# Every gathered table row from the second sixteen on asked for as two halves

## The chip, the cores and the metric

The kernel runs on the 8 cores of one Trainium2 chip. Each core works on 128 of the 1024 tokens, and no core waits for another. The time is that of the slowest core in device microseconds. The profile is of one execution, taken on the core that was slowest in it (core 7).

## The reference

One layer of a decoder trunk, in float32, on x of 1024 tokens by 1024 channels:

```python
h = rmsnorm(x, norm1_g)
x = x + hybrid_mixer(h, ...)            # attention, two convolutions, one output projection
h = rmsnorm(x, norm2_g)
x = x + peer(h, peer_wq, peer_keys, peer_u, peer_v)

def peer(xc):                           # 128 x 128 experts of one neuron each
    q = (xc @ wq).reshape(T, 8, 2, 128)
    sub = einsum("thcd,hcnd->thcn", q, keys)
    s_top, i_top = top_k(sub, 16)       # 16 best of 128 keys, twice
    cand = s_top[:, :, 0, :, None] + s_top[:, :, 1, None, :]
    sel_s, sel_i = top_k(cand, 16)      # 16 best of 256 sums
    eid = i1 * 128 + i2                 # expert of each token, head and rank
    g = softmax(sel_s)
    act = gelu(einsum("thkd,td->thk", u_tab[eid], xc))
    return einsum("thk,thkd->td", g * act, v_tab[eid])
```

Each token takes 8 heads times 16 experts, and each expert is a row of u_tab (1024 floats) and a row of v_tab (1024 floats).

## The kernel before

The two expert tables stand side by side in memory, as one table of 16384 rows of 2048 floats (8 KB): the first 4 KB are the row of u, the last 4 KB the row of v. A core's 128 tokens are two pieces of 64. The 8 heads are taken in 4 pairs, so that 128 partitions hold 64 tokens times 2 heads. A piece then has 4 pairs times 16 ranks, 64 slots, and the kernel 128 slots, numbered g = 0 to 127. A slot needs one indirect DMA, issued by GpSimd, that gathers 128 rows of 8 KB, one for each partition, 1 MB in all.

What is done for slot g, in this order:

- VectorE's `dot` (L1390) multiplies the first half of the gathered rows (u) with the token's h, and sums: one number for each partition. It counts up `dotted`.
- ScalarE (L1044, L1046, L1049) makes the Gelu of it, scales it by the gate and writes it as a diagonal matrix.
- TensorE's `expert_sum` (L862) multiplies the second half of the rows (v) with that diagonal into the sum, in two matmuls that the profile shows as four. It counts up `summed`.
- GpSimd's `next_gather` asks for slot g + 8.

The rows lie in a ring of 8 buffers of 8 KB for each partition (`RING`), and 2 more (`FIRST`) that only slots 0 and 1 use; `rows_at(g)` names the buffer. A buffer is asked for again when its slot's sum is done (L635, `pool.wait_ge(summed, ...)`). One semaphore for each buffer (`gathered`) is counted up by 16 as a gather lands. The last slot alone, g = 127, is gathered as two halves of 4 KB (L639), one behind the other, with two tables of numbers (`last_halves`, made by VectorE at L1378 and L1379) and a semaphore of its own for the second half.

All engines run through one written order. A prologue does the mixer of the first piece, the keys and values of all tokens, and the first choice of experts. Then a loop over the 128 slots does, for each, `dot`, the steps that a list has put into the slot (the mixer of the second piece in slots 10 to 54, and for each pair the choosing of its 16 experts, done before its first row is to be asked for) and `sum`. GpSimd does little else in that loop: the gathers, and the two inverse roots of the second piece's norms. The constant `DMA_SCRATCH = 1024` is the number of bytes of each partition that hold the descriptors of GpSimd's DMAs.

Of the kernel before, what the change touches and what calls it, by code (L numbers as in the profile page):

```python
# [18 lines left out]
F32, F32R, BF16, I32, U32 = mybir.dt.float32, mybir.dt.float32r, mybir.dt.bfloat16, mybir.dt.int32, mybir.dt.uint32  # L19

CORES = 8
P = 128
SEQ = 1024
D = 1024
TT = SEQ // P
KT = D // P
PIECES = 2
# [21 lines left out]
PAIRS = PH // 2  # L49
TOPK = 16  # L50
SLOTS = PAIRS * TOPK
# [11 lines left out]
RING = 8  # L63

FIRST = 2
# [167 lines left out]
def rows_at(g):  # L233

    if g < FIRST:
        return RING + g, 1
    return (g - FIRST) % RING, (g - FIRST) // RING + 1
# [21 lines left out]
def build(nc, a, table, out):  # L259
    mem = Memory(nc, DMA_SCRATCH + 128, nc.sbuf_usable_end)  # L260
# [8 lines left out]
    rows = places[0:2] + places[4:6] + places[2:8:4] + places[3:8:4]  # L269
# [81 lines left out]
    chosen = mem.sb("chosen", [P, 2, TOPK])  # L351
    gate_sum = mem.sb("gate_sum", [P, 1])
    expert = mem.sb("expert", [P, PIECES * SLOTS], U32)
    last_halves = mem.sb("last_halves", [P, 2], U32)
    gate, act_in = mem.sb("gate", [P, PIECES * SLOTS]), mem.sb("act_in", [P, SLOTS])
    act_out = mem.sb("act_out", [P, SLOTS])
    diag = [mem.sb(f"diag{i}", [P, T]) for i in range(DIAGS)]
# [16 lines left out]
    with ExitStack() as ctx:  # L374
# [55 lines left out]
        seeded, exp_asked, exp_ready, expert_ready, topped = (  # L430
            sem("seeded"), sem("exp_asked"), sem("exp_ready"), sem("expert_ready"), sem("topped"))
        gathered = [sem(f"gathered{i}") for i in range(RING + FIRST)]
        last_gathered, halves_ready = sem("last_gathered"), sem("halves_ready")
        dotted, gate_ready, diag_ready, summed = sem("dotted"), sem("gate_ready"), sem("diag_ready"), sem("summed")
        out_kept, stored = [sem(f"out_kept{i}") for i in range(2)], sem("stored")
        dve_step, act_step = sem("dve_step"), sem("act_step")
# [148 lines left out]
        @block.gpsimd  # L585
        def _(pool):

            pool.memset(minus_half[:], -0.5).then_inc(made, 1)
            pool.iota(iota_i[:], pattern=[[1, HALF]], base=0, channel_multiplier=0).then_inc(made, 1)
            pool.memset(ident[:], 0.0).then_inc(made, 1)  # L590
            pool.memset(ident_dup[:], 0.0).then_inc(made, 1)
            pool.memset(same_group[:], 0.0).then_inc(made, 1)
            pool.memset(ones[:], 1.0).then_inc(made, 1)
            pool.wait_ge(made, 6)
            pool.tensor_copy(iota[:], iota_i[:]).then_inc(made, 1)
            pool.affine_select(out=ident[:], in_=ident[:], compare_op=ALU.not_equal, fill=1.0, base=0,
                               pattern=[[-1, P]], channel_multiplier=1).then_inc(made, 1)
            for i, base in enumerate((0, T, -T)):
                pool.wait_ge(made, 8 + i)
                pool.affine_select(out=ident_dup[:], in_=ident_dup[:], compare_op=ALU.not_equal, fill=1.0, base=base,  # L600
                                   pattern=[[-1, P]], channel_multiplier=1).then_inc(made, 1)
            pool.wait_ge(made, MADE)
            pool.tensor_copy(ident_b[:], ident[:]).then_inc(pads_made, 1)
            pool.tensor_copy(iota16[:], iota[:, 0:TOPK]).then_inc(pads_made, 1)
            for half in range(P // LN_GROUP):
                at = slice(half * LN_GROUP, (half + 1) * LN_GROUP)
                pool.wait_ge(pads_made, 2 + half)
                pool.memset(same_group[at, at], 1.0 / LN_GROUP).then_inc(pads_made, 1)
            pool.wait_ge(pads_made, 4)
            pool.memset(q_diag[:], 0.0).then_inc(pads_made, 1)  # L610

            def gather(g):
                if g == 0:
                    pool.wait_ge(eight_ready, 1)
                elif g == EIGHT or (g > EIGHT and g % TOPK == 0):

                    pool.wait_ge(expert_ready, g // TOPK + 1)
                if g == 0:

                    pool.wait_ge(*full("query", 0, 0))  # L620
                if g == FIRST:

                    pool.wait_ge(*full("key", TT - 1))
                if g == FIRST + RING // 2:
                    pool.wait_ge(value_half, 1)
                if g == FIRST + RING * 3 // 4:
                    for n in range(VALUES_LAST, TT):
                        pool.wait_ge(*full("value", n))
                last = g - RING
                if last >= FIRST:  # L630

                    pool.wait_ge(summed, last + 1)
                buffer, _ = rows_at(g)
                if g == PIECES * SLOTS - 1:
                    pool.wait_ge(halves_ready, 1)  # L635

                    half_rows = table.rearrange("n (h d) -> (n h) d", h=2)
                    for half, landed in enumerate((gathered[buffer], last_gathered)):
                        pool.indirect_dma_start(rows[buffer][:, half * D:(half + 1) * D], None, half_rows,  # L639
                                                bass.IndirectOffsetOnAxis(ap=last_halves[:, half:half + 1], axis=0)).then_inc(landed, 16)  # L640
                else:
                    pool.indirect_dma_start(rows[buffer][:], None, table,  # L642
                                            bass.IndirectOffsetOnAxis(ap=expert[:, g:g + 1], axis=0)).then_inc(gathered[buffer], 16)

            def inverse_root(of, to=None):

                return pool.tensor_tensor(of if to is None else to, of, minus_half[:].broadcast_to(of.shape), ALU.pow)  # L647

            def token_rms(s):
                pool.wait_ge(tok_asked, s + 1)  # L650
                at = slice(2 * s, 2 * s + 2)
                inverse_root(tok_ms[:, at], tok_r[:, at]).then_inc(tok_root, 1)

            def group_norm(turn):
                pool.wait_ge(asked, turn + 1)
                inverse_root(group_r[:]).then_inc(root, 1)

            def norm2(s):
                pool.wait_ge(rms2_asked, s + 1)
                inverse_root(rms2_r[:, s:s + 1]).then_inc(rms2_root, 1)  # L660

            def first_gathers(first, last):
                for g in range(first, last):
                    gather(g)

            def next_gather(g):
                if RING + FIRST <= g + RING < PIECES * SLOTS:
                    gather(g + RING)

            run({"token_rms": token_rms, "q_sums": lambda: group_norm(norm_turn("q_norm")),  # L670
                 "key_sums": lambda n: group_norm(norm_turn("key_norm", n)), "combine_sums": lambda s: group_norm(norm_turn("combine", s)),
                 "norm2_sum": norm2, "gathers": first_gathers, "dot": lambda g: None, "sum": next_gather, "end": lambda s: None})

        @block.tensor
        def _(pe):
# [180 lines left out]

            def expert_sum(g):
                pe.wait_ge(diag_ready, g + 1)
                if g == PIECES * SLOTS - 1:
                    pe.wait_ge(last_gathered, 16)  # L860
                for half in range(2):
                    last = pe.matmul(sum_place(g // SLOTS, half), diag[g % DIAGS][:],  # L862
                                     rows[rows_at(g)[0]][:, D + half * HALF:D + (half + 1) * HALF], start=False, stop=(g % SLOTS == SLOTS - 1))
                last.then_inc(summed, 1)
# [198 lines left out]
        def _(dve):  # L1063
# [7 lines left out]
            def then(ins):  # L1071

                dve.wait_ge(dve_step, mark(ins))
# [252 lines left out]
            def choose(s, p, part):  # L1326

                i = s * PAIRS + p
# [39 lines left out]
                if part == 5:  # L1368
                    for c in range(2):
                        last = dve.tensor_tensor(pick[:, c], pick[:, c], best_id[:, c].unsqueeze(1).broadcast_to([P, TOPK, TOPK]), ALU.mult)  # L1370
                    then(last)
                    then(dve.tensor_reduce(chosen[:], pick[:], AX.X, ALU.add))
                    some = slice(0 if i else EIGHT, TOPK)
                    dve.scalar_tensor_tensor(expert[:, slots][:, some], chosen[:, 0, some], float(N_KEYS), chosen[:, 1, some],
                                             ALU.mult, ALU.add).then_inc(expert_ready, 1)
                    if i == PIECES * PAIRS - 1:
                        dve.wait_ge(expert_ready, i + 1)
                        then(dve.tensor_scalar(last_halves[:, 0:1], expert[:, PIECES * SLOTS - 1:], 1, None, ALU.logical_shift_left))  # L1378
                        dve.tensor_scalar(last_halves[:, 1:2], last_halves[:, 0:1], 1, None, ALU.bitwise_or).then_inc(halves_ready, 1)  # L1379
                    dve.tensor_scalar(gate[:, slots], sel[:], sel[:, 0:1], None, ALU.subtract).then_inc(exp_asked, 1)  # L1380
                if part == 6:
                    dve.wait_ge(exp_ready, i + 1)
# [78 lines left out]
```

## Time and profile before

| | |
|---|---|
| median of 3 runs | 591.52 us (590.95 to 591.62) |
| the profiled execution | 591.62 us |
| its span, core 7 | 589.6 us |
| spans of the 8 cores | 584.7 to 589.6 us |
| busy share PE, DVE, ACT, POOL | 72%, 56%, 37%, 28% |
| bytes that the core's DMA moved | 172.76 MB, of them 134.23 MB by GpSimd's queue |
| mean over the span | 293 GB/s |

The span is what the profiler saw on the core from its first to its last instruction; the execution took 2.0 us more. The first gather starts at 145.3 us of the span, the last at 564.6 us. PE is TensorE, DVE is VectorE, ACT is ScalarE, POOL is GpSimd, SPq is the queue of SyncE. The DMA share is the mean over the core's 16 DMA engines of the part of the time in which they had a packet in hand. A matmul counts as busy while it is slow as well, so PE's 72% is not a rate: the granted clock is 0.5 of full speed, the lower of its two levels (1.2 GHz), at the end of the kernel.

### The profile page before, as it was taken

What the parts mean: (1) busy time and instruction counts of PE and PEld (TensorE: products, weight loads), DVE (VectorE), ACT (ScalarE), POOL (GpSimd) and SP (SyncE); (2) the same over time, 40 slices, a digit from 0 to 9 for tenths busy, and PEclk for the clock granted to TensorE, in tenths of its full rate; (3) what the DMA queues carried; (4) which work ended last, traced back from release to release, by engine and by line L of the source; (5) the groups of instructions that cost most, each with busy time, mean ns of one, the idle gap of its engine ahead of it and who ended that gap; (6) DMA issues with size and microseconds to landing.
All of it is one profiled execution on the core that took longest, in us unless ns stands there. A gap on an engine that the chain in (4) does not pass through costs nothing.

```text
span 589.6 us, 5587 instructions; the slowest of 8 cores (584.7 to 589.6 us)
## 1 busy us (share of the span) xinstructions
PE 424.7 (72%) x1730; PEld 198.4 (34%) x1730; DVE 328.1 (56%) x801; ACT 216.9 (37%) x554; POOL 166.8 (28%) x166
## 2 busy tenths in 40 slices
PE   2999989989984676859658557656756765665664
PEld 1879678746742232434112102101210210100000
DVE  3786494534574566734665394385457447543443
ACT  4643124323151464744242333324224233422222
POOL 3032110112532233224443333323333323223220
PEclk9999989999999698789797757675765866555556
DMA  7999537340899999999999999999999999999994
GB/s 200 317 335 316 180 91 267 144 125 1 274 326 332 328 339 341 326 340 322 340 330 334 338 331 338 338 319 339 336 328 325 342 341 337 338 326 324 336 335 140
DMA packets 26573, 172.76 MB, mean 293 GB/s; under 512 B 3120, under 2 KB 3248, under 8 KB 8496
## 3 DMA queue, kind: packets, MB, share of 16 engines
q0 software_dynamic: 18576, 134.23, 68.2%
q1 hardware_dynamic: 7968, 38.18, 19.5%
q8 instruction: 14, 0.23, 0.2%
q14 instruction: 15, 0.12, 0.1%
HBM read 171.87 MB, written 0.52 MB: 292 GB/s over the span
## 4 chain that ended last, share of the span: by engine, by line
DMA 48%; PE 31%; DVE 10%; ACT 4%; issue 4%; SPq 1%; POOL 1%; DVEq 0%; ACTq 0%; POOLq 0%
DMA rows<-in_table,expert 41%; PE out_ps L727 8%; PE out_ps L862 6%; DVE rows L1390 4%; PE turn_ps L695 4%; DMA wq_late<-in_wq 3%; DMA w_kv<-in_w_kv 2%; PE wide_ps L727 2%; PE turn_ps L824 2%; DMA wq_pair<-in_wq 2%; PE wide_ps L747 1%; PE turn_ps L764 1%; PE wide_ps L703 1%; ACT diag L1049 1%; ACT act_out L1046 1%
## 5 line engine op out<-in xcount | busy, mean ns | idle before, releaser
L862 PE MATMUL out_ps<-rows,diag 128*64 128x512 f32 x512 | 200.5, 881 | 130.7 <-ACT diag L1049 130.2
L1390 DVE CUSTOM_DVE_ANT_0 rows<-rows,h 128x1024 f32<-128x1024 f32 x128 | 155.8, 1225 | 138.2 <-DMA rows<-in_table,expert 137.3
L642 POOL DMA_INDIRECT rows<-in_table,expert x127 | 135.7, 1068 | 278.9 <-PE out_ps L862 251.8
L862 PEld LDWEIGHTS out_ps<-rows,diag 128*64 128x64 f32 x512 | 34.4, 176 | 264.1 <-ACT diag L1049 257.2
L1044 ACT ACTIVATE act_out<-act_in 128x1 f32<-128x1 f32 x128 | 25.9, 202 | 226.4 <-DVE act_in L1390 223.5
L1049 ACT ACTIVATE diag<-ident_dup,act_out 128x64 f32<-128x64 f32 x128 | 44.7, 349 | 4.2
L1046 ACT ACTIVATE act_out<-act_out,gate 128x1 f32<-128x1 f32 x128 | 37.9, 296 | 4.2
L647 POOL TENSOR_TENSOR group_r<-group_r,minus_half 128x8 f32<-128x8 f32 x11 | 20.0, 1814 | 67.5 <-DVE group_r L1185 67.4
L727 PE MATMUL out_ps<-w_hi,x_hi 128*128 128x512 f32 x40 | 17.2, 429 | 11.1 <-DVE w_kv_lo L1252 11.1
L695 PE MATMUL turn_ps<-own,w_conv 128*128 128x188 f32 (+2 forms) x160 | 23.4, 309 | 0.0
L824 PE MATMUL turn_ps<-wq_pair,h2T 128*64 128x256 f32 x160 | 20.9, 405 | 3.2 <-DMA wq_pair<-in_wq 2.4
L695 PEld LDWEIGHTS turn_ps<-own,w_conv 128*128 128x128 f32 x160 | 22.9, 204 | 0.3 <-issue 0.2
L1336 DVE MAX8 best<-sub 128x8 f32<-128x128 f32 x30 | 7.3, 284 | 20.7 <-ACT sub L1023 20.6
L824 PE MATMUL turn_ps<-wq_late,h2T 128*64 128x256 f32 x96 | 13.9, 427 | 6.1 <-DMA wq_late<-in_wq 6.1
L824 PEld LDWEIGHTS turn_ps<-wq_pair,h2T 128*64 128x64 f32 x160 | 12.7, 150 | 15.7 <-issue 9.0
L727 PE MATMUL out_ps<-w_hi,x_t_lo 128*128 128x512 f32 x40 | 16.6, 414 | 0.0
L727 PE MATMUL out_ps<-w_kv_lo,x_hi 128*128 128x512 f32 x40 | 16.5, 413 | 0.0
L1142 DVE SCALAR_TENSOR_TENSOR conv<-glu,small,conv 128x128 f32<-128x128 f32 x60 | 16.2, 346 | 0.2
L787 PE MATMUL wide_ps<-w_out,mixed 128*64 128x512 f32 x64 | 15.7, 614 | 0.0
L1044 ACT ACT_TABLE_LOAD x12 | 15.4, 1283 | 0.2
L764 PEld LDWEIGHTS turn_ps<-values,probT 128*128 128x128 f32 x96 | 13.2, 214 | 3.3 <-issue 2.2
L764 PE MATMUL turn_ps<-values,probT 128*128 128x128 f32 x96 | 14.0, 303 | 0.0
(209 smaller groups left out, 564.8 us busy)
## 6 DMA issues: line engine op xcount, KB each, us to landing
wq_pair<-in_wq SPq DMA_DIRECT2D x3, 2048.0 KB, 13.5
w_conv<-in_w_conv SPq DMA_DIRECT2D x5, 1024.0 KB, 7.4
w_kv<-in_w_kv SPq DMA_DIRECT2D x8, 512.0 KB, 11.8
x_tok<-in_x_tok SPq DMA_DIRECT2D x8, 512.0 KB, 12.9
w_out<-in_w_out SPq DMA_DIRECT2D x2, 2048.0 KB, 10.9
wq_late<-in_wq SPq DMA_DIRECT2D x2, 2048.0 KB, 14.7
w_q<-in_w_q SPq DMA_DIRECT2D x1, 2048.0 KB, 17.7
rows<-in_table,expert POOLq DMA_INDIRECT x127, 20.1
```

The source lines that it names most:

```text
L642: pool.indirect_dma_start(rows[buffer][:], None, table, bass.IndirectOffsetOnAxis(ap=expert[:, g:g + 1], axis=0)).then_inc(gathered[buffer ...
L647: return pool.tensor_tensor(of if to is None else to, of, minus_half[:].broadcast_to(of.shape), ALU.pow)
L695: last = pe.matmul(place("conv_in", j)[:, i * COLS + first:(i + 1) * COLS], w_conv[j % 2][:, k, i * P:(i + 1) * P], own[:, k, first:], sta ...
L727: last = pe.matmul(place(kind, n)[:, 0:DA], x_part[:, k], w_part[:, c, k], start=(k == 0 and i == 0), stop=(k == KT - 1 and i == 2))
L764: last = pe.matmul(place("outputs", s, h)[:, 0:DV], probT[:, b], values[:, b, h * DV:(h + 1) * DV], start=(b == 0), stop=(b == blocks - 1))
L824: last = pe.matmul(place(*job)[par * T:(par + 1) * T, 0:2 * P], h2T[s][:, k], wq_places[load_of(s, p)][:, k, par * 2 * P:(par + 1) * 2 * P ...
L862: last = pe.matmul(sum_place(g // SLOTS, half), diag[g % DIAGS][:], rows[rows_at(g)[0]][:, D + half * HALF:D + (half + 1) * HALF], start=F ...
L1044: then(act.activation(at, act_in[:, g % SLOTS:g % SLOTS + 1], ACT.Gelu))
L1046: then(act.activation(at, at, ACT.Copy, scale=gate[:, g:g + 1]))
L1049: act.activation(diag[g % DIAGS][:], ident_dup[:, 0:T], ACT.Copy, scale=at).then_inc(diag_ready, 1)
L1142: ins = dve.scalar_tensor_tensor(into[:, ct], x, weights[:, ct, j:j + 1], into[:, ct], ALU.mult, ALU.add)
L1390: dve.tensor_tensor_reduce(out=row[:, 0:D], in0=row[:, 0:D], in1=h2[g // SLOTS][:], scale=1.0, scalar=0.0, op0=ALU.mult, op1=ALU.add, accu ...
```

## The change

Slots 0 to 15 are gathered as before. From slot 16 on each slot has two indirect DMAs of 128 times 4 KB: the first half (u) of slot g + 8 is issued when the dot of slot g is done, the second (v) when its sum is. VectorE makes the numbers of the half rows for each sixteen slots but the first, the number doubled, and the number doubled plus one. The second halves have ten semaphores of their own, for which TensorE's sum waits.

```diff
-    last_halves = mem.sb("last_halves", [P, 2], U32)
+    halves = mem.sb("halves", [P, 2, PIECES * SLOTS], U32)
...
-        last_gathered, halves_ready = sem("last_gathered"), sem("halves_ready")
+        halves_ready = sem("halves_ready")
+        gathered_v = [sem(f"gathered_v{i}") for i in range(RING + FIRST)]
...
                 buffer, _ = rows_at(g)
-                if g == PIECES * SLOTS - 1:
-                    pool.wait_ge(halves_ready, 1)
-
-                    half_rows = table.rearrange("n (h d) -> (n h) d", h=2)
-                    for half, landed in enumerate((gathered[buffer], last_gathered)):
-                        pool.indirect_dma_start(rows[buffer][:, half * D:(half + 1) * D], None, half_rows,
-                                                bass.IndirectOffsetOnAxis(ap=last_halves[:, half:half + 1], axis=0)).then_inc(landed, 16)
-                else:
-                    pool.indirect_dma_start(rows[buffer][:], None, table,
-                                            bass.IndirectOffsetOnAxis(ap=expert[:, g:g + 1], axis=0)).then_inc(gathered[buffer], 16)
+                pool.indirect_dma_start(rows[buffer][:], None, table,
+                                        bass.IndirectOffsetOnAxis(ap=expert[:, g:g + 1], axis=0)).then_inc(gathered[buffer], 16)
+
+            def half_row(g, half):
+
+                if g % TOPK == 0:
+                    pool.wait_ge(halves_ready, g // TOPK)
+                buffer, _ = rows_at(g)
+                landed = (gathered, gathered_v)[half][buffer]
+                pool.indirect_dma_start(rows[buffer][:, half * D:(half + 1) * D], None, table.rearrange("n (h d) -> (n h) d", h=2),
+                                        bass.IndirectOffsetOnAxis(ap=halves[:, half, g:g + 1], axis=0)).then_inc(landed, 16)
...
-            def next_gather(g):
+            def next_gather(g, half):
+
                 if RING + FIRST <= g + RING < PIECES * SLOTS:
-                    gather(g + RING)
+                    if g + RING < TOPK:
+                        if half:
+                            gather(g + RING)
+                        return
+                    pool.wait_ge(summed if half else dotted, g + 1)
+                    half_row(g + RING, half)
...
-                 "norm2_sum": norm2, "gathers": first_gathers, "dot": lambda g: None, "sum": next_gather, "end": lambda s: None})
+                 "norm2_sum": norm2, "gathers": first_gathers, "dot": lambda g: next_gather(g, 0), "sum": lambda g: next_gather(g, 1), "end": lambda s: None})
...
             def expert_sum(g):
                 pe.wait_ge(diag_ready, g + 1)
-                if g == PIECES * SLOTS - 1:
-                    pe.wait_ge(last_gathered, 16)
+                if g >= TOPK:
+                    buffer, loads = rows_at(g)
+                    pe.wait_ge(gathered_v[buffer], 16 * (loads - sum(rows_at(i)[0] == buffer for i in range(TOPK))))
...
-                    if i == PIECES * PAIRS - 1:
+                    if i:
                         dve.wait_ge(expert_ready, i + 1)
-                        then(dve.tensor_scalar(last_halves[:, 0:1], expert[:, PIECES * SLOTS - 1:], 1, None, ALU.logical_shift_left))
-                        dve.tensor_scalar(last_halves[:, 1:2], last_halves[:, 0:1], 1, None, ALU.bitwise_or).then_inc(halves_ready, 1)
+                        then(dve.tensor_scalar(halves[:, 0, slots], expert[:, slots], 1, None, ALU.logical_shift_left))
+                        dve.tensor_scalar(halves[:, 1, slots], halves[:, 0, slots], 1, None, ALU.bitwise_or).then_inc(halves_ready, 1)
```

GpSimd's program around slot 16, before. The rows are instructions in their order; rows2 to rows7 are buffers of the ring, and behind each stand the semaphores that it waits for.

```order
L642 DMA rows2_54<-in_table,expert_139 128x2048 [waits summed]
L642 DMA rows6_58<-in_table,expert_139 128x2048 [waits summed]
L642 DMA rows3_55<-in_table,expert_139 128x2048 [waits summed,expert_ready]
L642 DMA rows7_59<-in_table,expert_139 128x2048 [waits summed]
L642 DMA rows0_52<-in_table,expert_139 128x2048 [waits summed]
```

The same place in the changed program:

```order
L635 DMA rows2_54<-in_table,expert_139 128x2048 [waits summed]
L635 DMA rows6_58<-in_table,expert_139 128x2048 [waits summed]
L644 DMA rows3_55<-in_table,halves_140 128x1024 [waits halves_ready,dotted]
L644 DMA rows3_55<-in_table,halves_140 128x1024 [waits halves_ready,summed]
L644 DMA rows7_59<-in_table,halves_140 128x1024 [waits dotted]
L644 DMA rows7_59<-in_table,halves_140 128x1024 [waits summed]
L644 DMA rows0_52<-in_table,halves_140 128x1024 [waits dotted]
```

Slot 16 is the first with two DMAs (128x1024 is half a row), and from there GpSimd's program alternates between a wait for a dot and a wait for a sum. It is 275 instructions long where it was 164, by 111 more DMAs.

The end of GpSimd's program, before:

```order
L642 DMA rows1_53<-in_table,expert_139 128x2048 [waits summed]
L642 DMA rows4_56<-in_table,expert_139 128x2048 [waits summed]
L642 DMA rows5_57<-in_table,expert_139 128x2048 [waits summed]
L642 DMA rows2_54<-in_table,expert_139 128x2048 [waits summed]
L639 DMA rows6_58<-in_table,last_halves_140 128x1024 [waits halves_ready,summed]
L639 DMA rows6_58<-in_table,last_halves_140 128x1024
```

And in the changed program:

```order
L644 DMA rows5_57<-in_table,halves_140 128x1024 [waits dotted]
L644 DMA rows5_57<-in_table,halves_140 128x1024 [waits summed]
L644 DMA rows2_54<-in_table,halves_140 128x1024 [waits dotted]
L644 DMA rows2_54<-in_table,halves_140 128x1024 [waits summed]
L644 DMA rows6_58<-in_table,halves_140 128x1024 [waits dotted]
L644 DMA rows6_58<-in_table,halves_140 128x1024 [waits summed]
```

Slot 127 (buffer rows6) was in two halves already, both asked for at once behind a sum; now its first half stands behind a dot, and slot 126 (rows2) is in halves too. TensorE's program has as many instructions as before and in the same order.

## Rows read from the trace of the kernel before

**Rows 1.** The page: DMA share in tenths and GB/s, in 40 slices of 14.7 us.
```profile
DMA  7999537340899999999999999999999999999994
GB/s 200 317 335 316 180 91 267 144 125 1 274 326 332 328 339 341 326 340 322 340 330 334 338 331 338 338 319 339 336 328 325 342 341 337 338 326 324 336 335 140
```

**Rows 2.** The page: costliest groups: busy, mean ns | idle before, what ended it.
```profile
L862 PE MATMUL out_ps<-rows,diag 128*64 128x512 f32 x512 | 200.5, 881 | 130.7 <-ACT diag L1049 130.2
L1390 DVE CUSTOM_DVE_ANT_0 rows<-rows,h 128x1024 f32<-128x1024 f32 x128 | 155.8, 1225 | 138.2 <-DMA rows<-in_table,expert 137.3
L642 POOL DMA_INDIRECT rows<-in_table,expert x127 | 135.7, 1068 | 278.9 <-PE out_ps L862 251.8
```

**Rows 3.** The page: the chain that ended last, shares of the span.
```profile
DMA 48%; PE 31%; DVE 10%; ACT 4%; issue 4%; SPq 1%; POOL 1%; DVEq 0%; ACTq 0%; POOLq 0%
```

**Rows 4.** Busy time by stretch: PE, PEld, DVE, ACT, POOL, clock, DMA share, GB/s.
```profile
300.00:330.00 30.00, 20.00 (x88) 6.37 (x88) 15.84 (x30) 12.18 (x37) 11.94 (x11) 0.89 0.99 335
530.00:560.00 30.00, 18.29 (x38) 2.65 (x36) 11.84 (x20) 7.71 (x28) 8.56 (x10) 0.50 0.99 328
```

**Rows 5.** GpSimd's gathers, line 642: durations, time from issue to landing.
```profile
L642 POOL DMA_INDIRECT rows<-in_table,expert x127: 936/944/1954, 145.3 to 559.9; - x127
DMA to landing us min/median/max: 7.2/20.1/23.9
```

**Rows 6.** One slot in order of time: start, duration, engine, [idle before <-releaser].
```profile
555.15 1.23 DVE L1390 CUSTOM_DVE_ANT_0 rows<-rows,h 128x1024 f32<-128x1024 f32 x1 [2.10 <-DMA rows<-in_table,expert]
...
556.99 0.35 ACT L1049 ACTIVATE diag<-ident_dup,act_out 128x64 f32<-128x64 f32 x1
557.38 0.30 PEld L862 LDWEIGHTS out_ps<-rows,diag 128*64 128x64 f32 x4 [3.04 <-ACT diag L1049]
557.39 1.98 PE L862 MATMUL out_ps<-rows,diag 128*64 128x512 f32 x4 [1.36 <-ACT diag L1049]
...
559.88 0.94 POOL L642 DMA_INDIRECT rows<-in_table,expert  x1 [2.40 <-PE out_ps L862]
```

**Rows 7.** DMA packets by queue from 300 to 560 us: packets, MB, share.
```profile
DMA packets 12032, 86.78 MB, mean 334 GB/s; under 512 B 1348, under 2 KB 1348, under 8 KB 1476
...
q0 software_dynamic: 11862, 86.40, 98.8%
q1 hardware_dynamic: 160, 0.26, 0.3%
```

**Rows 8.** The same from 20 to 50 us, SyncE's loads alone.
```profile
DMA packets 2236, 9.95 MB, mean 332 GB/s; under 512 B 228, under 2 KB 356, under 8 KB 1850
...
q1 hardware_dynamic: 2234, 9.93, 99.8%
```

**Rows 9.** The same from 5 to 20 us, SyncE's loads alone.
```profile
DMA packets 2127, 4.32 MB, mean 288 GB/s; under 512 B 144, under 2 KB 144, under 8 KB 2127
...
q1 hardware_dynamic: 2127, 4.32, 98.4%
```

**Rows 10.** The same from 575 to 579 us, where slot 127's halves are moved.
```profile
DMA packets 275, 1.34 MB, mean 336 GB/s; under 512 B 32, under 2 KB 32, under 8 KB 190
...
q0 software_dynamic: 275, 1.34, 94.4%
```

**Rows 11.** What the halved last slot takes on its engines.
```profile
L639 POOL DMA_INDIRECT rows<-in_table,last_halves x2: 936/1199/1462, 563.4 to 564.6; - x2
L1378 DVE TENSOR_SCALAR last_halves<-expert x1: 153/153/153, 503.8 to 503.8; 128x1 uint32<-128x1 uint32 x1
```

**Rows 12.** GpSimd in order of time around its longest wait.
```profile
253.00 0.95 POOL L642 DMA_INDIRECT rows<-in_table,expert  x1 [0.27 <-issue]
255.59 0.94 POOL L642 DMA_INDIRECT rows<-in_table,expert  x1 [1.65 <-PE out_ps L862]
266.70 0.94 POOL L642 DMA_INDIRECT rows<-in_table,expert  x1 [10.17 <-PE out_ps L862]
```

**Rows 13.** The end of the kernel: the chain, start and duration.
```profile
559.88 19.88 DMA rows<-in_table,expert
...
579.79 1.23 DVE rows L1390
...
582.02 3.70 PE out_ps L862 x8
```

## The prediction

> **What bounds the kernel now.** I read the slices of the page first. From the twelfth on the DMA share is a 9 in every slice but the last and the rate stays at 319 to 342 GB/s, whatever the other engines do [rows 1]. The costliest groups then tell who waits for whom: VectorE's dot idles 137.3 us for gathered rows, TensorE's sum idles for the diagonals that the dot leads to, and GpSimd's gathers idle for sums [rows 2]. So it is a circle, gather, dot, sum, gather; what limits a circle is the part that never idles. The busy times of two stretches say which: in 30 us VectorE works 12 to 16 us, GpSimd 9 to 12, TensorE 18 to 20, the DMA engines 99% [rows 4]. A gather takes 20.1 us from issue to landing [rows 5] where a slot's 1.049 MB take 1.049 / 335 = 3.13 us. 6.4 gathers are therefore in flight, of 8 buffers. The chain of waits has only 48% DMA in it [rows 3], which would mislead alone: its 31% PE include the prologue.
>
> The ask for the next row stands behind the sum, and that costs a buffer some 4.7 us, from the start of the dot at 555.15 to the ask at 559.88 [rows 6]. This is the time that the change shortens, for one half. It is time of a buffer, not of the DMA engines: with 6.4 gathers queued they have their next packet. At most the idle 1% could come back, and since the packets of a window are only counted to 98.8 + 0.3% in the longest one [rows 7], that is 0.009 x 420 us = 3.8 us at the very best.
>
> **What is removed.** The wait for the sum ahead of the first half. Nothing is late because of it. I cost its removal at 0, with the bound of -3.8 us above.
>
> **What is added on GpSimd.** 111 DMAs. One takes 944 ns in the median [rows 5], the mean is 1068 [rows 2], and 0.27 us lie between two that follow at once [rows 12]. A slot then needs 2 x (1.07 + 0.27) = 2.7 us of GpSimd, in a slot of 3.13 us. That is hidden, but with 14% to spare where there were 57%. Within a slot: the first half's issue runs beside the sum, which ends some 3 us behind the dot's end [rows 6], the second one's behind it. Behind GpSimd's new wait for the dot stand only its next gather and the two inverse roots of the second piece, which come after the same dot on VectorE anyway. Cost 0, and the rival below has the other end.
>
> **What is added on VectorE.** Two instructions for each of 7 sixteens where there were two in all, so 12 more. The nearest row is 153 ns for 128x1 [rows 11]; 12 x 0.153 = 1.8 us over 370 us on an engine that idles 137.3 us for DMA [rows 2]. Cost 0; if all of it lay bare, 1.8 us.
>
> **What is added on TensorE.** A wait for the second half. The halves are queued one behind the other, so v lands half a slot, 1.6 us, behind u. The dot takes 1.23 us and the diagonal is ready 557.39 - 555.15 = 2.2 us after the dot's start [rows 6]. The wait is over before it is reached. Cost 0; at worst v's lag shows once, at the end, 1 us.
>
> **What is added in the DMA queues.** This is the resource that never idles, so here every nanosecond counts. A gather of 1 MB is 128 packets of 8 KB and 16 small ones that count the semaphore: 144. As two halves it is 256 packets of 4 KB and 32 small ones: 288. The bytes are the same. What a packet costs beyond its bytes no row shows alone, so I compare stretches with full queues and packets of different size, by the time of an engine for a MB:
>
> - 300 to 560 us, 8 KB rows: (0.988 + 0.003) x 16 x 260 / 86.66 = 47.6 us for a MB, with 12022 / 86.66 = 139 packets in it [rows 7].
> - 20 to 50 us, mostly 4 KB: 0.998 x 16 x 30 / 9.93 = 48.2 us, 225 packets [rows 8].
> - 5 to 20 us, 2 KB: 0.984 x 16 x 15 / 4.32 = 54.7 us, 492 packets [rows 9].
> - 575 to 579 us, slot 127's halves among the last 8 KB rows: 0.944 x 16 x 4 / 1.34 = 45.1 us, 205 packets [rows 10].
>
> Against the first row the slopes are (48.2 - 47.6) / 86 = 7 ns, (54.7 - 47.6) / 353 = 20 ns, and (45.1 - 47.6) / 66 = -38 ns for a packet. The last one is of 4 us at the very end, where the traffic of the other cores is running out too, so I give it little weight, but it says that the cost may be nothing. The changed kernel has 275 packets in a MB, closest to the 225 of 20 to 50 us. I take 9 ns, a little above its 7 towards the 20. For a slot: 144 more packets on 16 engines are 9 on each, 9 x 9 = 81 ns; for 111 slots 9.0 us. The ends: 0 and 9 x 20 ns x 111 = 20.0 us.
>
> By the Trainium skill, DMA: Bandwidth & Descriptors, section Bandwidth, small transfers show a floor of about 10.5 ns a packet; the sum by that figure, an estimate, would be 9 x 10.5 x 111 = 10.5 us, and rows 8 and 9 lie on both sides of it.
>
> **The end of the kernel.** Now slot 126 lands whole, its dot starts at 579.79, the dot of 127 right behind it, and the sums of both end together at 585.72 [rows 13]. With 126 in halves, its first half is there half a slot sooner and its dot leaves the way of the last one. The gain is at most one dot, 1.2 us, and less as the second half of 127 still comes last. I take -0.8 us.
>
> **Sum.** 9.0 - 0.8 = +8.2 us. The profiled execution took 591.62 us, 2.0 more than its span, and lies 0.1 us over the median of the runs, 591.52. 591.6 + 8.2 = 599.8, rounded to 599.5 for the part of the packet cost that may hide in stalls.
>
> **Rivals.**
>
> *A. The memory is the bound, not the DMA engines' packets: no change.* For it: the rate is 332 GB/s with packets of 4.4 KB [rows 8] and 334 with 7.2 KB [rows 7], nearly flat, as of a cap outside the engines; a few ns more on each packet would then only shorten its stall. Against it: 288 GB/s with 2 KB and full queues [rows 9]. Price: 0 to +1.5 us for packets, -0.8 at the end, so 590.8 to 592.3, and 591.5 in the middle. The Trainium skill, HBM Reference, section Specifications (TRN2), has just this rule: the two cores of a memory domain share its bandwidth, some 358 GB/s each, below what a core streams alone. The 334 GB/s of rows 7 lie 7% under it, so the rule may be what holds here; by it the sum would be near zero.
>
> *B. Faster: reads of half the size are spread better, or the idle 1% closes.* This is the other side. It decides if an engine's time for a MB falls below 47.6 us, and the only row for that is the one at 575 to 579 us [rows 10]. At half of its difference, 1.25 us for a MB, 16 engines save 0.082 us a slot, 9.1 us in all: 582.5. With the idle time alone, up to 3.8 us: 588. Against it: all other full stretches say that smaller packets are not cheaper.
>
> *C. The queue in flight gets too short, or GpSimd too slow: worse than the forecast.* Descriptors lie in 1024 bytes of a partition. If no more DMAs than now fit, seven halves are in flight and not seven rows: 11 us of work, where 20.1 are queued today [rows 5]. GpSimd then sits in its issue until one has landed, its issues grow above 0.944 us, and the 16 engines, which do not keep step, run out sooner. GpSimd once waits 10.17 us [rows 12], nearly all of those 11. By the Trainium skill, the same DMA page, a descriptor has 16 bytes and a 128-partition transfer gives each engine 9 of them, so 64 places would hold seven transfers. Price: another 1% of the 370 us of the ring, 3.5 us, and a stall of a few us at one or two places, on top of the packets: 603 to 611.
>
> **Chances.** Packet cost in full or for the most part, 594 to 603: 50%. A: 20%. C, or packets at 20 ns: 18%, up to 611. B: 12%. The measurement tells from no change about 0.2%, that is 590.3 to 592.7. Slower by more than that: the forecast and C, 0.68. Same: 0.20. Faster: 0.12. The range 590 to 608 leaves out nearly all of B and the end of C; the forecast's own is 594 to 603.
>
> **What would show it.** Right: in a stretch like 300 to 560 us the DMA share stays at 99%, the rate falls from 334 to about 326 GB/s, and an engine's time for a MB rises to 48.8 us with 275 packets in it; VectorE still idles for DMA. A: the rate stays at 334. B: it rises. C: the DMA share falls below 98%, and the durations of GpSimd's gathers lie well above 944 ns, with 11 us to landing. If TensorE's sum idles for a DMA in place of the diagonal, v comes late and my zero for that wait is wrong. The prediction is wrong on its main step if the time is outside 594 to 603.

## The result and the profile after

The changed kernel takes 602.4 us (median of 4 runs, 601.4 to 608.0) where the kernel before, run beside it, takes 591.2. The ratio is 1.018, with a 95% interval from 1.012 to 1.024, which makes 10.7 us. Run again with more rounds it was 1.016 (1.014 to 1.018), 9.4 us. The change costs 9 to 11 us, where 8 were forecast. In some executions, whatever the kernel, cores show a lower clock and take some per cent longer; the ratios leave these out, while the times beside them are medians of all runs.

The page of the changed kernel, profiled at 601.37 us with a span of 599.5 us: the DMA share and rate in 40 slices (now 15.0 us each), the chain of waits by engine, and the costliest groups, with mean ns and the idle time before them.

```profile
DMA  7999437542999999999999999999999999999994
GB/s 202 313 334 300 176 116 237 162 102 74 277 330 339 336 329 315 313 332 325 331 322 329 323 326 323 319 323 313 325 330 325 325 327 320 322 324 324 320 321 144
...
DMA 26%; PE 26%; POOL 17%; DVE 12%; issue 12%; ACT 5%; SPq 1%; DVEq 0%; POOLq 0%; ACTq 0%
...
L644 POOL DMA_INDIRECT rows<-in_table,halves x224 | 261.2, 1166 | 117.6 <-issue 98.4
L871 PE MATMUL out_ps<-rows,diag 128*64 128x512 f32 x512 | 196.1, 863 | 144.8 <-ACT diag L1058 126.4
L1399 DVE CUSTOM_DVE_ANT_0 rows<-rows,h 128x1024 f32<-128x1024 f32 x128 | 155.0, 1224 | 119.2 <-DMA rows<-in_table,halves 114.6
```

Against [rows 1] the digits of the DMA share in the ring are the same nines, and the numbers under them are lower, mostly 313 to 332 where they were 319 to 342. That pair of lines holds the result: the engines are as busy as before and move less. GpSimd's line is the one that looks alarming. Its 277 instructions keep it 51% busy where it was 28%, the chain has 17% of it in place of 1% [rows 3], and it does not wait for sums now (251.8 us in [rows 2]) but for "issue", 98.4 us. VectorE still waits for the rows, as in [rows 2]. The experiments below are there to tell these two readings apart, a slower DMA and a busier GpSimd.

The packets by queue from 300 to 560 us, which answer to [rows 7]:

```profile
DMA packets 23124, 83.97 MB, mean 323 GB/s; under 512 B 2584, under 2 KB 2584, under 8 KB 23112
...
q0 software_dynamic: 22952, 83.57, 99.1%
q1 hardware_dynamic: 160, 0.26, 0.3%
```

The share is 99.4% in both queues together, where it was 99.1%. An engine's time for a MB is 0.994 x 16 x 260 / 83.83 = 49.3 us, from 47.6, with 276 packets in it and not 139. The difference, 1.7 us over 137 packets, is 13 ns a packet in this execution.

The durations of the single packets in the trace show the same directly. From 300 to 560 us, over all 8 cores, an 8 KB packet of the kernel before took 309 ns in the median and 387.8 in the mean, a 4 KB packet of the changed kernel 159 and 199.7, and a packet of the 4 bytes that count a semaphore 9 ns in both. Two halves take 2 x 159 = 318 ns, which is 9 more than the whole row in the median, and 11.6 more in the mean. With the one more semaphore packet, a slot costs each engine 8 x 9 + 9 = 81 ns by the medians and 8 x 11.6 + 9 = 102 ns by the means, 9.0 to 11.3 us over 111 slots.

GpSimd in order of time, start and duration, with the idle time before each and its releaser:

```profile
503.13 0.93 POOL L644 DMA_INDIRECT rows<-in_table,halves  x1 [1.18 <-DVE act_in L1399]
504.38 1.56 POOL L644 DMA_INDIRECT rows<-in_table,halves  x1 [0.32 <-issue]
506.32 0.94 POOL L644 DMA_INDIRECT rows<-in_table,halves  x1 [0.38 <-issue]
507.58 1.67 POOL L644 DMA_INDIRECT rows<-in_table,halves  x1 [0.32 <-issue]
```

Every second issue takes 1.6 us, and behind it the next starts at once: when GpSimd gets to a wait, the dot or the sum has mostly been done for some time. It runs behind the other engines, held up in its issues. The chain near the end shows how long a half then takes to land, and how the kernel ends (start, duration):

```profile
564.30 10.90 DMA rows<-in_table,halves
...
581.56 9.80 DMA rows<-in_table,halves
...
593.62 2.00 PE out_ps L871 x4
...
595.64 0.69 DVE out_sb L1406
```

These halves land 10 to 11 us after their issue, where a whole row took 20.1 [rows 5]. Half of the bytes are in flight. And the waits of TensorE's sum, in total, times, longest, which but for 0.2 us were all for the diagonal before:

```profile
PE out_ps L871 <- ACT diag L1058: 126.4, 76, 12.0
PE out_ps L871 <- DMA rows<-in_table,halves: 11.0, 6, 2.7
```

### The profile page after: what moved, and what is told of

Read it like the earlier page. It is cut to its first block, busy times and chain, and to the rows that moved or that the text cites. A ratio compares the mean times of both kernels' runs of the same rounds, so it can differ in the third digit from the quotient of the medians.

```text
span 599.5 us, 5827 instructions; the slowest of 8 cores (593.8 to 599.5 us)
## 1 busy us (share of the span) xinstructions
PE 416.3 (69%) x1730; PEld 196.5 (33%) x1730; DVE 329.1 (55%) x813; ACT 215.8 (36%) x554; POOL 306.1 (51%) x277
## 4 chain that ended last, share of the span: by engine, by line
DMA 26%; PE 26%; POOL 17%; DVE 12%; issue 12%; ACT 5%; SPq 1%; DVEq 0%; POOLq 0%; ACTq 0%
DMA rows<-in_table,halves 21%; POOL rows L644 16%; PE out_ps L735 7%; DVE rows L1399 5%; PE out_ps L871 5%; PE turn_ps L703 4%; DMA wq_pair<-in_wq 3%; DMA w_kv<-in_w_kv 2%; PE wide_ps L735 2%; PE turn_ps L832 1%; PE wide_ps L795 1%; PE wide_ps L711 1%; PE turn_ps L772 1%; POOL group_r L649 1%; PE turn_ps L720 1%
## 5 line engine op out<-in xcount | busy, mean ns | idle before, releaser
L644 POOL DMA_INDIRECT rows<-in_table,halves x224 | 261.2, 1166 | 117.6 <-issue 98.4
L871 PE MATMUL out_ps<-rows,diag 128*64 128x512 f32 x512 | 196.1, 863 | 144.8 <-ACT diag L1058 126.4
L635 POOL DMA_INDIRECT rows<-in_table,expert x16 | 17.0, 1064 | 45.6 <-PE out_ps L871 25.4
L832 PE MATMUL turn_ps<-wq_pair,h2T 128*64 128x256 f32 x160 | 21.7, 416 | 4.7 <-DMA wq_pair<-in_wq 3.8
L649 POOL TENSOR_TENSOR tok_r<-tok_ms,minus_half 128x2 f32<-128x2 f32 x4 | 2.8, 705 | 39.2 <-DVE tok_ms L1185 39.2
L703 PE MATMUL turn_ps<-own,w_conv 128*128 128x188 f32 (+2 forms) x160 | 21.7, 295 | 0.0
L703 PEld LDWEIGHTS turn_ps<-own,w_conv 128*128 128x128 f32 x160 | 21.2, 190 | 0.4 <-issue 0.2
L832 PE MATMUL turn_ps<-wq_late,h2T 128*64 128x256 f32 x96 | 15.7, 473 | 4.8 <-DMA wq_late<-in_wq 4.8
L832 PEld LDWEIGHTS turn_ps<-wq_pair,h2T 128*64 128x64 f32 x160 | 13.2, 154 | 16.7 <-issue 9.1
## 6 DMA issues: line engine op xcount, KB each, us to landing
w_out<-in_w_out SPq DMA_DIRECT2D x2, 2048.0 KB, 11.3
```

Source lines behind the costliest of these rows:

```text
L635: pool.indirect_dma_start(rows[buffer][:], None, table, bass.IndirectOffsetOnAxis(ap=expert[:, g:g + 1], axis=0)).then_inc(gathered[buffer ...
L703: last = pe.matmul(place("conv_in", j)[:, i * COLS + first:(i + 1) * COLS], w_conv[j % 2][:, k, i * P:(i + 1) * P], own[:, k, first:], sta ...
L832: last = pe.matmul(place(*job)[par * T:(par + 1) * T, 0:2 * P], h2T[s][:, k], wq_places[load_of(s, p)][:, k, par * 2 * P:(par + 1) * 2 * P ...
```

## The experiments

The theory, P: each packet takes some nanoseconds of a DMA engine beyond its bytes (12 in the first expectation, 9 in the later ones), the engines are full, and the halves have 144 packets more a slot, 9 on each engine. Its rivals are stated with each run. A loss in us is the ratio's, of the time of the kernel before. Each ratio is to the kernel before, run on the same chip in turn.

**The changed kernel once more.**

> The changed kernel once more, for a narrower interval than its first 4 runs gave. Theory P (each packet costs time on the DMA engines beyond its bytes, some 12 ns by the first profile of the changed kernel): ratio to before 1.018, between 1.014 and 1.022. Theory Q (the loss comes from a DMA queue that is only seven halves long): the same. It tells nothing apart, it is the base of the others.

Measured: 599.87 us, ratio 1.0160 (1.0142 to 1.0177). 9.4 us over 111 x 9 packets are 9.4 ns each. From 300 to 560 us the two queues show

```profile
q0 software_dynamic: 23247, 84.65, 99.0%
q1 hardware_dynamic: 160, 0.26, 0.3%
```

so 0.993 x 16 x 260 / 84.91 = 48.6 us for a MB, 1.1 more than in [rows 7] and 8 ns a packet. One execution differs from the other by this much; the ratio over many runs is the better measure. Over the 8 cores the 4 KB packets took 198.4 ns in the mean here, so two of them 9.0 ns more than an 8 KB packet's 387.8.

**Both halves behind the sum.** The packets stay, the early ask goes.

```diff
...
-                    pool.wait_ge(summed if half else dotted, g + 1)
-                    half_row(g + RING, half)
+                    if half:
+                        pool.wait_ge(summed, g + 1)
+                        half_row(g + RING, 0)
+                        half_row(g + RING, 1)
```

> Both halves of a slot are asked for behind its sum, the first no longer behind the dot. The packets are those of the changed kernel. Theory P: no difference from the changed kernel, ratio to before 1.018 (within 0.003 of it). Rival R (asking for the first half ahead brings something that the packets then overpay): slower than the changed kernel, 1.022 or more. Theory Q: same as the changed kernel, since seven halves are in flight either way.

Measured: 598.74 us, ratio 1.0156 (1.0140 to 1.0173). With the early ask, which is what the change is about, the ratio is 1.0160, so no worth of it is seen. The loss comes with the cut into halves. As GpSimd is held up in its issues in both, the ask could hardly come early here; the next run has room for it.

**Twice the room for descriptors.** Is GpSimd's being held up a cause, or a symptom?

```diff
-DMA_SCRATCH = 1024
+DMA_SCRATCH = 2048
...
-    halves = mem.sb("halves", [P, 2, PIECES * SLOTS], U32)
+    second = mem.sb("second", [P, PIECES * SLOTS], U32)
...
-                                        bass.IndirectOffsetOnAxis(ap=halves[:, half, g:g + 1], axis=0)).then_inc(landed, 16)
+                                        bass.IndirectOffsetOnAxis(ap=(expert, second)[half][:, g:g + 1], axis=0)).then_inc(landed, 16)
...
```

> The changed kernel with 2048 bytes of each partition for descriptors in place of 1024, for which the numbers of the first halves are written over the experts' numbers. If the room for descriptors is what holds the changed kernel to seven DMAs in flight, some 14 will be, and from issue to landing 18 to 20 us and not 9. Theory P: the time stays, ratio to before 1.018 (within 0.003), the rate in the ring 323 GB/s. Theory Q: it comes back to 1.000 to 1.008.

Measured: 600.50 us, ratio 1.0183 (1.0167 to 1.0198). The time from issue to landing of its halves, and its queue from 300 to 560 us:

```profile
DMA to landing us min/median/max: 12.5/21.7/26.3
...
q0 software_dynamic: 23219, 84.55, 99.2%
```

The room for descriptors is what had held the changed kernel to half of the bytes in flight: with twice the room the median is 21.7 us. And it brought nothing back: the ratio is 0.002 above that of the changed kernel, 1 us, and the intervals overlap. So the short queue is a symptom that costs nothing here, and the early ask, with its room given, brings nothing either.

**The kernel before with half of the room.** The same question from the other side, whole rows with a short queue.

```diff
-DMA_SCRATCH = 1024
+DMA_SCRATCH = 512
```

> The kernel before, whole rows, with 512 bytes for descriptors in place of 1024: if seven gathers fit in 1024, three fit in 512, so some 9 us from issue to landing, as in the changed kernel. Theory P: no difference from before, ratio 0.998 to 1.004. Theory Q: 1.012 to 1.020, as the changed kernel.

Measured: 592.63 us, ratio 1.0042 (1.0024 to 1.0060). Its gathers, durations and landing, and its queue from 300 to 560 us:

```profile
L642 POOL DMA_INDIRECT rows<-in_table,expert x127: 936/1564/1997, 146.5 to 571.7; - x127
...
DMA to landing us min/median/max: 7.3/8.9/17.4
...
q0 software_dynamic: 11834, 86.20, 99.0%
```

Here GpSimd is held up as in the changed kernel (1564 ns in the median where it was 944 [rows 5]) and rows land after 8.9 us, and it costs 2.5 us (1.4 to 3.5). That is a little more than P expected and a fourth of the loss. The engines stay at 99.0% even with this queue. As three whole gathers are a coarser queue than seven halves, and the run before this one found no cost at seven halves, the short queue is not where the change's time went.

**Only the second 64 slots in halves.**

```diff
...
-                    if g + RING < TOPK:
+                    if g + RING < 64:
...
-                if g >= TOPK:
+                if g >= 64:
```

> The changed kernel with halves only from slot 64 on, half of the slots. Theory P: half of the loss, 63 newly halved slots of 111, ratio 1.0085 to 1.010. Rival M (the loss sits in the stage of slots 16 to 63, where SyncE's loads of 16 KB packets run beside the gathers and the engines take turns between the two): 1.000 to 1.004.

Measured: 590.65 us, ratio 1.0096 (1.0081 to 1.0110). The kernel before took 585.30 us in this series, 4.8 less than in the last one; why is not known, and only ratios are compared between the two. 5.6 us over 63 x 9 packets are 9.9 ns each. The loss is in proportion to the slots cut, within the intervals, and those beside SyncE's loads are no worse than the others.

**More DMAs, but whole rows: by tokens.** Each slot from 16 to 126 in two DMAs of 64 partitions. The second takes the row numbers of the slot eight before, so that this kernel does not compute the layer.

```diff
...
+                        for part, landed in enumerate((gathered[buffer], gathered_v[buffer])):
+                            at = slice(part * T, (part + 1) * T)
+                            pool.indirect_dma_start(rows[buffer][at], None, table,
+                                                    bass.IndirectOffsetOnAxis(ap=expert[0:T, g - 8 * part:g - 8 * part + 1], axis=0)).then_inc(landed, 16)
...
```

> The kernel before with every slot from 16 to 126 asked for as two DMAs of 64 partitions of whole 8 KB rows, both behind the sum; the second takes the numbers of another slot's rows, so its rows are others of the table. Twice the DMAs, the same data packets of 8 KB. Theory P, by packets: only the semaphore packets double, 1 more on each engine a slot, some 9 ns x 111 = 1 us: ratio 1.000 to 1.004. Rival D (it is the number of DMAs, with GpSimd's issues and the completions, that costs, not the size of the packets): 1.012 or more, as the changed kernel. Both may rise by some tenths of a per cent, since no half of a slot is used before the other has landed.

Measured: 743.95 us in the median of 6 runs (687.8 to 773.1) beside 585.3, with cores from 632.9 to 771.3 us in the profiled one, which is the longest of the six; the runs are too uneven for a ratio. Neither theory expected this. The slowest core from 300 to 560 us:

```profile
DMA packets 9038, 59.44 MB, mean 229 GB/s; under 512 B 1797, under 2 KB 1797, under 8 KB 1925
...
q0 software_dynamic: 8747, 57.33, 99.0%
```

The engines are full, and a MB takes 0.99 x 16 x 260 / 57.33 = 72 us of engine time in place of 47.6. The other cores move 236 to 314 GB/s in this stretch, all less than the 334 of [rows 7]. The data packets are of 8 KB as before, and the small ones are only 16 more a slot, as expected, so the packets themselves are slower. That they are written into 64 partitions at a time and not 128 is the likeliest reason; it is not shown, as which rows are read changed too. As a test of the number of DMAs the run is spoilt by that, so I made another.

**Packets without bytes.** Behind each whole row from slot 16 to 126 a second gather of 4 bytes for each of n partitions, once with n = 128 and once with n = 16. The latter has as many DMAs as the changed kernel, the former also as many pieces.

```diff
...
+                    if g >= TOPK:
+                        if g >= TOPK + 8:
+                            pool.wait_ge(crumb[g % 8], 16 * ((g - TOPK) // 8))
+                        pool.indirect_dma_start(crumbs[0:n, g % 8:g % 8 + 1], None, table.rearrange("n (m e) -> (n m) e", e=1),
+                                                bass.IndirectOffsetOnAxis(ap=expert[0:n, g:g + 1], axis=0)).then_inc(crumb[g % 8], 16)
...
```

> The kernel before, whole rows, with a second small gather behind each slot's from 16 to 126: 128 partitions of 4 bytes, that nobody reads. It adds the 144 packets a slot that the halves add (9 on each engine), without cutting the rows. Theory P (a packet costs about 9 ns by itself): ratio 1.013 to 1.020, as the changed kernel. Rival S (what costs is that the rows' reads are of 4 KB and not 8 KB, by the memory's side): 1.000 to 1.006.

Measured: 595.10 us beside 585.49, ratio 1.0177 (1.0130 to 1.0225), 10.4 us (7.6 to 13.2).

> The same with 16 partitions of 4 bytes: the same number of DMAs as in the changed kernel, but only 32 packets more a slot, 2 on each engine. Theory P: 111 x 2 x 9 ns = 2 us, ratio 1.002 to 1.006. Rival D (the number of DMAs, GpSimd's issues and the completions are what costs): as the one with 128 partitions, 1.013 to 1.020.

Measured: 588.54 us, ratio 1.0049 (1.0036 to 1.0061), 2.9 us (2.1 to 3.6).

So whole rows with 9 more pieces on each engine lose what the changed kernel loses, and with 2 more pieces a fourth of it: 10.4 / (111 x 9) = 10.4 ns, 2.9 / (111 x 2) = 13 ns, and from one to the other 7.5 / (111 x 7) = 9.7 ns, with 6 to 13 inside the intervals. The number of DMAs and of GpSimd's issues is the same in both, so that at most 2.9 us are theirs. Nor does the loss need a read of 4 KB, since no row is cut.

One thing differs between the two beside the pieces, and P's expectations left it out. The small gathers take room for descriptors too, the one of 128 partitions as much as a whole row's. Whole rows land after 10.4 to 10.7 us with n = 128 and after 15.0 to 15.1 with n = 16 (medians of cores 4 to 7), so fewer are in flight. The kernel before with half of the room, whose rows land still sooner, lost 2.5 us. Up to that much of the 10.4 us may be the queue's, which would leave 7.9 ns a piece.

The traces hold a trap for who counts packets here. The first line below is of n = 128, 300 to 560 us, the second of n = 16:

```profile
q0 software_dynamic: 14218, 84.77, 97.3%
```

```profile
q0 software_dynamic: 14568, 86.87, 99.0%
```

The 8 pieces of 4 bytes that an engine has of 128 partitions stand as one packet in the trace (32 bytes, 15 ns), so both show the same number for a MB, 168. But with 128 partitions the engines are busy 97.3% and not 99.0%. The short queue does not explain that, as the kernel with the still shorter one stays at 99.0%. Probably part of the pieces' time lies between packets and looks like idle time; the trace does not show what fills it.

**All rows from 1 MB of the table.** Do packets hide in the memory's stalls? From slot 16 on the row number is the second key's alone, so that these two kernels do not compute the layer.

```diff
-                    dve.scalar_tensor_tensor(expert[:, slots][:, some], chosen[:, 0, some], float(N_KEYS), chosen[:, 1, some],
+                    dve.scalar_tensor_tensor(expert[:, slots][:, some], chosen[:, 0, some], 0.0 if i else float(N_KEYS), chosen[:, 1, some],
```

> The kernel before, with the expert numbers of slots 16 on replaced by the second key's number alone, so that all rows come from the first 128 of the table (1 MB) and not from all 16384 (128 MB). The values differ, the bytes and packets do not. It asks what the 79 ns are that an 8 KB packet takes in the mean above its median of 309 ns. If they are the memory's (the place of the rows matters), the rate changes by several per cent from 333 GB/s; if they are the engines' own, it stays.

Measured: 583.34 us, ratio 0.9970 (0.9958 to 0.9982).

> The changed kernel with the same replacement. Theory P: the cost of a packet does not depend on the memory's stalls, so this stands to the one before it as the changed kernel to the kernel before, 8 to 11 us longer. Rival A (the memory sets the rate, and packet costs hide in its stalls): if the stalls shrink in these two, the difference between them grows above 9 us, and if they grow, it vanishes.

Measured: 594.49 us, ratio to the kernel before 1.0151 (1.0132 to 1.0170), and to the one with whole rows from 1 MB 594.49 / 583.34 = 1.019 by the medians. The queues from 300 to 560 us, whole rows and then halves:

```profile
q0 software_dynamic: 12039, 87.68, 99.2%
q1 hardware_dynamic: 160, 0.26, 0.3%
```

```profile
q0 software_dynamic: 23212, 84.52, 98.9%
q1 hardware_dynamic: 160, 0.26, 0.3%
```

The place of the rows moves the time by 0.3%. The rate with whole rows is 339 GB/s here, where a kernel with rows from everywhere in the next series has 337 (the one with more room, below). So the stalls are not made by the rows being far apart. By the ratios, 1.0151 / 0.9970, the halves cost 10.6 us here (about 9 to 12), 11 ns a packet, and no less than with rows from everywhere. Packet by packet over the 8 cores it is 2 x 197.6 ns for two halves and 384.7 for a whole row, 10.5 ns. That speaks against packets hiding in the memory's stalls. It does not show what the stalls are: an 8 KB packet takes 79 ns more in the mean than in the median, and whether two cores on one memory or something in the engines makes these 79 ns, and so the 334 GB/s, stays open.

**Only the last four slots in halves.**

```diff
...
-                    if g + RING < TOPK:
+                    if g + RING < 124:
...
-                if g >= TOPK:
+                if g >= 124:
```

> The changed kernel with halves only for the last four slots. Theory P: packets 3 x 81 ns = 0.2 us, and at the end the gain of 0.8 us that the prediction took for slot 126's first half landing sooner: ratio 0.997 to 1.001. If that gain is not there: 1.000 to 1.003.

Measured: 585.15 us, ratio 0.9995 (0.9986 to 1.0004). The middle is 0.3 us faster, where P had 0.2 us of packets less 0.8 at the end; 1.0 lies inside the interval. The gain at the end is not shown, and if it is there it is below a microsecond.

**More room for whole rows.** `DMA_SCRATCH = 1280` in the kernel before.

> The kernel before with 1280 bytes for descriptors, eight gathers in place of seven. Theory P: the ring of eight buffers has 6.4 gathers in flight and the engines are full, so no difference, 0.998 to 1.002. If the length of the queue still matters at seven rows, as the 0.4% between seven and three may say: 0.995 to 0.998.

Measured: 585.33 us, ratio 0.9999 (0.9987 to 1.0011). Its rows land after 19.8 us in the median, where they took 20.1 [rows 5], so that no more of them are in flight, and more room is of no use. None of the versions that compute the layer is shown to beat the kernel before.

## Why the prediction was right, and where it was not

The forecast, slower by 8 us through packets on engines that are never idle, held: the first comparison came to 10.7 us, the one with more runs to 9.4.

- *What bounds the kernel.* Right. The early ask shortens time of a buffer and not of the DMA engines, and without it the time is the same (1.0156 and 1.0160).
- *The packets, 9.0 us.* Right in kind and nearly in size. The runs gave 9.4, 9.9, 9.7 (6 to 13) and 11 ns (9 to 12), and the packets' own durations 9 to 12. That the size came out so near is in part luck: I took 9 ns from slopes of 7, 20 and -38, and the stretches behind the first two differ in more than the size of their packets. The stretch from 575 to 579 us [rows 10], whose -38 ns I gave little weight, was no guide indeed: the changed kernel moves 363 GB/s from 585 to 589 us, all in packets of 4 KB or less, so it is the end of the kernel that is fast, whatever the packets.
- *The signature.* I had said 326 GB/s and 48.8 us for a MB at a share of 99%. The profile with the result shows 323 and 49.3 at 99.4%, the one of the second run 327 and 48.6 at 99.3%.
- *GpSimd, cost 0.* The cost was right, the picture was not. I had 2.7 us of work in a slot and 14% to spare; in fact it is held up in its issues, mean 1166 ns, and no longer keeps pace with the dots. It costs nothing because what holds it up is a full queue, as the run with twice the room shows.
- *The wait for the second half, "over before it is reached".* Missed. TensorE waited for v 6 times, 11.0 us in all. With the DMA engines at 99.4% it can't have cost much, but the half slot between u and v that I reckoned with is only a mean.
- *The end, -0.8 us.* Not shown by the run that asked for it (0.9995, with 1.0 inside the interval). Without this term the sum is 9.0 us, nearer to what was measured.
- *Rounding down for packets hidden in stalls.* Wrong, though by 0.3 us: the loss is no smaller than the packets' sum.
- *Rival A, the memory as the bound, 20%.* Falls, by the ratio and by the two runs on 1 MB, as far as it says that packets cost nothing. By the Trainium skill, HBM Reference, section Specifications (TRN2), a core has a share of some 358 GB/s when its neighbour streams too. The 334 and 323 GB/s lie below it in both kernels; a rate that falls with the size of the packets is not a fixed share. Part of what holds the rate may still be the memory's, as said above.
- *Rival C, a short queue.* Its queue was there as described, some seven in flight and 10 to 11 us to landing, but its price was not: twice the room gave nothing back. What it predicted of the profile (GpSimd's issues above 944 ns) was seen, and would have proved it wrongly if that had been the only thing looked at. The share, which it said would fall below 98%, stayed at 99.4%, and was the line that told.
- *Rival B, faster.* Nothing of it was seen.

## What to carry to other kernels

With the DMA engines full, asking earlier did not help, and cutting a transfer cost by the number of its pieces: here about 9 to 11 ns of an engine for every further one, 1.6 to 1.8% when 8 KB rows become 4 KB rows. Look at the DMA share and the rate together. Here the share stayed while the rate fell, and that was a price for pieces; a share that falls speaks for a wait, though the run with 128 pieces of 4 bytes shows that very small pieces can lower it too. An engine that issues and is held up by a full queue can look like a bottleneck and not be one: give the queue room and see if the time moves.

## What I had not expected of the hardware

- In the median a packet took 9 ns with 4 bytes, 159 with 4 KB and 309 with 8 KB: 9 ns, and 150 for each 4 KB.
- Two gathers of 64 partitions each in place of one of 128, same bytes and 8 KB rows, took the cores from 334 GB/s [rows 7] to between 229 and 314 in the ring, and the kernel from 585 us to 744 in the median. Its semaphore packets took 14 ns in place of 9 as well. The cause is not shown.
- The room for descriptors can set how many gathers are in flight, and GpSimd's DMA instruction then takes longer: 512 bytes for each partition gave 8.9 us to landing and 1564 ns an issue with whole rows, 1024 gave 20.1 us and 944 ns, 1280 no more. The Trainium skill, DMA: Bandwidth & Descriptors, section The descriptor swizzle, gives 9 descriptors on each engine for such a transfer. With rival C's 16 bytes for a descriptor, 1024 bytes would hold seven and 512 three, an estimate; the 6.4 rows in flight of the one and 8.9 / 3.15 = 2.8 of the other agree.
- Eight pieces of 4 bytes of one DMA stand as one packet of 32 bytes in the trace, and the engines then show more idle time (busy 97.3% in place of 99.0%).
- The kernel with its rows gathered from 1 MB of memory is only 0.3% faster than with rows from 128 MB.
